# A decoder layer on eight cores: keys and values of the first half kept in DRAM, four buffers for its final adds, and modulation, slots and transposes moved

## What was changed

- `FIRST_BLOCKS`: the third and fourth of the first modulation blocks go to banks 0 and 1, so they no longer wait for VectorE to empty the first two.
- Slots: at the start slot 2 counts as used last, so the next v blocks go to slots 0 and 1; the first three up blocks may use all three slots.
- The pieces of modulation blocks 20 to 23 start 16 groups later (a group is half a cell of the up stage), two per group over eight groups in place of four over four.
- Keys and values of the first half are stored to DRAM, head by head, and loaded in the second half in place of being computed again.
- The second half's mixing weights go to `kvgT[:, 0]`, loaded and masked during the first half's up stage.
- The first half's final adds have four buffers, and a piece is loaded two ahead; so in the second half, which keeps three.
- In the out stage the transposes of the first four rows (`turn_rows`) stand one part earlier on TensorE, and are taken one row earlier on ScalarE and VectorE.

```diff
-        for kt in range(nk512):
+        for kt in range(2 * blk, nk512):
             yield "keys", h, kt
             yield "values", h, kt
...
-               **{20 + i: (GROUP0["up"] + 16 + 16 * i, 4, 6) for i in range(4)}}
+               **{20 + i: (GROUP0["up"] + 32 + 16 * i, 2, 12) for i in range(4)}}
...
-        two = tag[:2] in beside or (tag[:2] == ("up", 0) and tag[2] <= 11)
+        two = tag[:2] in beside or (tag[:2] == ("up", 0) and 3 <= tag[2] <= 11)
         last = {x: n for n, x in enumerate(slots)}
+        last[2] = max(last[2], 9)
         slots.append(min(range(2 if two else 3), key=lambda x: last[x]))
...
+    keys_d = nc.dram_tensor("keys_scr", [16, 128, NT], BF16).ap()
+    values_d = nc.dram_tensor("values_scr", [16, 128, 8 * 129], BF16).ap()
...
-    WmT = scr[:, 0:2048].rearrange("p (g q) -> p g q", g=16)
+    WmT = [w.rearrange("p (g q) -> p g q", g=16) for w in (scr[:, 0:2048], kvgT[:, 0, :])]
...
-    x1p = ([xtr[:, 8192:10240].bitcast(F32), scr[:, 10240:12288].bitcast(F32)],
+    x1p = ([xtr[:, 8192:10240].bitcast(F32), scr[:, 10240:12288].bitcast(F32), kvgT[:, 1, :].bitcast(F32), scr[:, 8192:10240].bitcast(F32)],
            [kvgT[:, 0, :].bitcast(F32), kvgT[:, 1, :].bitcast(F32), kpe_dup[:, :].bitcast(F32)])
...
-                for j in FIRST_BLOCKS[p]:
-                    bank = ring.take()
+                for i, j in enumerate(FIRST_BLOCKS[p]):
+                    bank = banks[i - 2] if i >= 2 else ring.take()
...
-                    if kb % 4 == 0:
+                    if blk == 1 and kb == 0:
+                        e.wait_ge(*keys_in[hd].at(h))
+                    elif kb % 4 == 0 and kb // 4 >= 2 * blk:
                         e.wait_ge(*dve_t.at("keys", blk, h, kb // 4))
...
                 part(2, n)
-                part(3, n)
                 if n in (5, 6):
                     turn_rows(blk, 0, n - 5)
+                part(3, n)
...
-                if n in (5, 6):
-                    turn_rows(blk, 0, n - 5)
+                if n in (4, 5):
+                    turn_rows(blk, 0, n - 4)
...
         def mixing_weights(blk):
             if blk == 1:
-                e.wait_ge(*dve_e.at("final", 0, 15))
-            e.dma_start(out=WmT, in_=wsT_d).then_inc(*wm_in.inc(blk))
+                e.wait_ge(*group.at("ada", 23))
+            e.dma_start(out=WmT[blk], in_=wsT_d).then_inc(*wm_in.inc(blk))
...
-            elif tag == ("u", 1, 0):
+            elif tag == ("up", 0, 20):
                 mixing_weights(1)
+            elif tag == ("up", 0, 21):
                 mixing_mask(1)
...
             e.dma_start(out=x1_rows(blk, k), in_=x1p[blk][k % nb]).then_inc(*out_st[k % nb].inc(blk, k))
-            if k + nb < 2 * NTT:
-                x1_load(blk, k + nb)
+            if 0 <= k - nb + 2 < 2 * NTT - nb:
+                x1_load(blk, k + 2)
...
+            for h in range(16):
+                keys, values = KV[h % 2][0][:, 0:NT], KV[h % 2][1][:, 0:8, :]
+                kept = values_d[h].rearrange("p (k d) -> p k d", k=8)
+                if blk == 0:
+                    e.wait_ge(*dve_t.at("keys", 0, h, 1))
...
+                    e.dma_start(out=keys_d[h], in_=keys).then_inc(*keys_out[h % 2].inc(h))
+                    e.wait_ge(*act_t.at("values", 0, h, 1))
+                    e.dma_start(out=kept, in_=values).then_inc(*values_out[h % 2].inc(h))
+                else:
...
+                        e.wait_ge(*group.at("attended", 1, h - 2, 1))
+                        e.wait_ge(*keys_in[h % 2].at(h - 2))
+                        e.wait_ge(*values_in[h % 2].at(h - 2))
+                    e.dma_start(out=keys, in_=keys_d[h]).then_inc(*keys_in[h % 2].inc(h))
+                    e.dma_start(out=values, in_=kept).then_inc(*values_in[h % 2].inc(h))
...
-                for k in range(2):
+                for k in range(3):
                     x1_load(0, k)
+                e.wait_ge(*dve_d.at("gate", 0, 3, NTT - 1))
+                x1_load(0, 3)
```

More of the change, by code:

```diff
@@ L301, in program @@
         [dsig("%s%d" % (n, b)) for b in range(2)] for n in ("h1_stored", "h1_loaded", "x1_stored", "gate2_loaded"))
-    x1_in, out_st = ([dsig("%s%d" % (n, b)) for b in range(3)] for n in ("x1_loaded", "out_stored"))
+    x1_in, out_st = ([dsig("%s%d" % (n, b)) for b in range(4)] for n in ("x1_loaded", "out_stored"))
     w_in = [dsig("weights%d_loaded" % i) for i in range(3)]
+    keys_out, values_out, keys_in, values_in = (
+        [dsig("%s%d" % (n, b)) for b in range(2)] for n in ("keys_stored", "values_stored", "keys_loaded", "values_loaded"))
     loads = load_order()
@@ L451, in first_columns @@
                     for n in range(6):
+                        if kc == 0:
+                            open_bank(banks[n])
                         ins = e.matmul(banks[n].ap, lhsT=hT[:, n, kc, :], rhs=wv[:, kc, :], start=(kc == 0), stop=(kc == KC - 1))
@@ L478, in mix @@
                     ins = e.matmul(out[:, k * 128:(k + 1) * 128], lhsT=A3[:, n, g * 128:(g + 1) * 128],
-                                   rhs=WmT[:, g, :], start=True, stop=True)
+                                   rhs=WmT[blk][:, g, :], start=True, stop=True)
                 ins.then_inc(*group.inc("mix", blk, n, q4))
@@ L493, in v_stage @@
                             for k in range(4):
-                                ins = e.matmul(out[:, k * 128:(k + 1) * 128], lhsT=ones[:, :], rhs=WmT[:, q4 * 4 + k, :], start=True, stop=True)
+                                ins = e.matmul(out[:, k * 128:(k + 1) * 128], lhsT=ones[:, :], rhs=WmT[blk][:, q4 * 4 + k, :], start=True, stop=True)
                             ins.then_inc(*group.inc("colsum", blk, q4))
@@ L666, in attention @@
                         open_bank(banks[1])
-                    if kb % 4 == 0:
+                    if blk == 1 and kb == 0:
+                        e.wait_ge(*values_in[hd].at(h))
+                    elif kb % 4 == 0 and kb // 4 >= 2 * blk:
                         e.wait_ge(*act_t.at("values", blk, h, kb // 4))
@@ L940, in attention @@
                 elif what == "values":
-                    if h >= 2 and t == 0:
+                    if h >= 2 and t == 2 * blk:
                         e.wait_ge(*group.at("attended", blk, h - 2, 1))
+                        if blk == 0:
+                            e.wait_ge(*values_out[h % 2].at(h - 2))
                     e.wait_ge(*group.at("values", blk, h, t))
@@ L1303, in attention @@
                 elif what == "keys":
+                    if blk == 0 and h >= 2 and t == 0:
+                        e.wait_ge(*keys_out[hd].at(h - 2))
                     e.wait_ge(*group.at("keys", blk, h, t))
@@ L1456, in mixing_weights @@
             if blk == 1:
-                e.wait_ge(*dve_e.at("final", 0, 15))
-            e.dma_start(out=WmT, in_=wsT_d).then_inc(*wm_in.inc(blk))
+                e.wait_ge(*group.at("ada", 23))
+            e.dma_start(out=WmT[blk], in_=wsT_d).then_inc(*wm_in.inc(blk))
         def mixing_mask(blk):
             e.wait_ge(*wm_in.at(blk))
-            e.affine_select(out=WmT, in_=WmT, pattern=[[0, 16], [1, 128]], compare_op=ALU.is_ge, fill=0.0, base=0,
+            e.affine_select(out=WmT[blk], in_=WmT[blk], pattern=[[0, 16], [1, 128]], compare_op=ALU.is_ge, fill=0.0, base=0,
                             channel_multiplier=-1).then_inc(*pool_w.inc("mask", blk))
@@ L1564, in sync_program @@
             e.dma_start(out=posi, in_=pos_d[:, blk * NT:(blk + 1) * NT].partition_broadcast(128)).then_inc(*pos_in.inc(blk))
+            for h in range(16):
+                keys, values = KV[h % 2][0][:, 0:NT], KV[h % 2][1][:, 0:8, :]
+                kept = values_d[h].rearrange("p (k d) -> p k d", k=8)
+                if blk == 0:
+                    e.wait_ge(*dve_t.at("keys", 0, h, 1))
+                    if h >= 2:
+                        e.wait_ge(*keys_out[h % 2].at(h - 2))
+                        e.wait_ge(*values_out[h % 2].at(h - 2))
+                    e.dma_start(out=keys_d[h], in_=keys).then_inc(*keys_out[h % 2].inc(h))
+                    e.wait_ge(*act_t.at("values", 0, h, 1))
+                    e.dma_start(out=kept, in_=values).then_inc(*values_out[h % 2].inc(h))
+                else:
+                    e.wait_ge(*keys_out[h % 2].at(h))
+                    e.wait_ge(*values_out[h % 2].at(h))
+                    if h < 2:
+                        e.wait_ge(*pool_t.at("ones", 1, 1))
+                    else:
+                        e.wait_ge(*group.at("attended", 1, h - 2, 1))
[3 more added lines that the diff above has]
+                    e.dma_start(out=values, in_=kept).then_inc(*values_in[h % 2].inc(h))
             e.wait_ge(*group.at("nope", blk, 15, 1))
@@ L1604, in sync_program @@
             e.wait_ge(*x1_out[b].at(1, 6 + b))
+        e.wait_ge(*out_st[3].at(0, 15))
         for b, k in ((1, 13), (2, 14), (0, 15)):
```

## The computation

```python
# per sequence: S = 2048 positions, D = 2048, 16 heads, D_FF = 5632
mod = silu(c) @ w_ada + b_ada                      # 6 x 2048: shift, scale, gate of both sub-layers
h = rmsnorm(x) * (1 + scale1) + shift1
u, v, q_lat, kv_lat, k_pe, g_a, g_b = split(h @ w_in)
v = layernorm(gelu(v))                             # chunks of 128 positions, 16 channel groups
y_a = (gelu(u) * (einsum('bnpgd,gqp->bnqgd', v, w_s * tril) + b_s)) @ w_branch_a
q = rmsnorm(q_lat) @ w_uq                          # 128 + 64 (rotary) per head
k_nope, v_h = split(rmsnorm(kv_lat) @ w_ukv)       # 128 + 128 per head
y_b = causal_softmax_attention(q, [k_nope, rope(k_pe)], v_h) @ w_branch_b
x = x + gate1 * rmsnorm((sigmoid(g_a) * y_a + sigmoid(g_b) * y_b) @ w_out)
h = rmsnorm(x) * (1 + scale2) + shift2
gate_h, val_h = split(causal_conv3(h @ w_up))
x = x + gate2 * rmsnorm((silu(gate_h) * val_h) @ w_down)
```

## Where the time went without the edit

| | before |
|---|---|
| time, median of 3 runs (lowest to highest) | 4658.62 us (4649.96 to 4764.86) |
| profiled execution: its own time, its span | 4659.27 us, 4657.7 us |
| spans of the eight cores | 4626.8 to 4657.7 us |
| TensorE matmuls busy | 4215.8 us (91%) |
| VectorE, ScalarE, GpSimd busy | 1751.5, 1452.2, 113.0 us |

### Profiler output for the unedited kernel

One profiled execution on the slowest core, in us unless ns is written; L12 is line 12 of the kernel. 1 busy time (PEld: TensorE's weight loads), 2 busy tenths in 40 slices (PEclk: granted clock), 3 DMA queues, 4 the chain that ended last, 5 costly groups with the idle time before them and its releaser, 6 DMA issues.

```text
span 4657.7 us, 63150 instructions; the slowest of 8 cores (4626.8 to 4657.7 us)
## 1 busy us (share of the span) xinstructions
PE 4215.8 (91%) x23034; PEld 2058.2 (44%) x23034; DVE 1751.5 (38%) x3401; ACT 1452.2 (31%) x2688; POOL 113.0 (2%) x209
## 2 busy tenths in 40 slices
PE   1699998899975779999994999999999999999997
PEld 1344445544432334444442444566644444444443
DVE  1033447743344555540012301434222555555102
ACT  2232333410242334430032101566601444444101
POOL 0000000000000000000000000000000000000000
PEclk9799999999988889999997999999999999999998
DMA  9735843466464343333475333111233643343445
GB/s 187 133 69 108 165 88 67 74 129 115 118 133 75 73 90 75 71 73 77 100 178 121 73 73 66 22 22 27 65 73 75 188 82 73 75 84 66 82 102 145
DMA packets 46442, 432.18 MB, mean 93 GB/s; under 512 B 5152, under 2 KB 5184, under 8 KB 19136
## 3 DMA queue, kind: packets, MB, share of 16 engines
q0 software_dynamic: 25488, 328.22, 38.0%
q1 hardware_dynamic: 20656, 99.93, 6.8%
HBM read 718.57 MB, written 37.77 MB: 162 GB/s over the span
## 4 chain that ended last, share of the span: by engine, by line
PE 80%; DMA 12%; DVE 4%; issue 2%; ACT 1%; SPq 0%; DVEq 0%; POOL 0%; ACTq 0%; POOLq 0%
PE ps L747 24%; PE ps L766 12%; PE ps L548 9%; PE ps L537 9%; PE ps L515 5%; DMA sb_wslot<-w_ada 4%; PE ps L697 3%; PE ps L671 3%; PE ps L466 3%; PE ps L656 3%; PE ps L657 2%; DMA sb_mrg<-x 2%; DMA out<-sb_scr 2%; PE ps L583 1%; PE ps L612 1%
## 5 line engine op out<-in xcount | busy, mean ns | idle before, releaser
L747 PE MATMUL ps<-sb_mrg,sb_wslot 128*128 128x512 bf16 x5632 | 1232.5, 382 | 20.2 <-DMA sb_wslot<-w_up 18.8
L747 PEld LDWEIGHTS ps<-sb_mrg,sb_wslot 128*128 128x128 bf16 x5632 | 554.7, 99 | 694.6 <-issue 41.2
L548 PE MATMUL ps<-sb_big,sb_wslot 128*128 128x512 bf16 x2048 | 464.4, 380 | 7.1 <-DVE sb_mrg L1218 7.1
L537 PE MATMUL ps<-sb_big,sb_wslot 128*128 128x512 bf16 x2048 | 462.9, 379 | 0.0
L766 PE MATMUL ps<-sb_wslot,sb_big 128*128 128x512 bf16 x2048 | 460.8, 379 | 0.0
L548 PEld LDWEIGHTS ps<-sb_big,sb_wslot 128*128 128x128 bf16 x2048 | 200.7, 98 | 250.0 <-issue 9.5
L766 PEld LDWEIGHTS ps<-sb_wslot,sb_big 128*128 128x128 bf16 x2048 | 200.4, 98 | 241.6
L537 PEld LDWEIGHTS ps<-sb_big,sb_wslot 128*128 128x128 bf16 x2048 | 200.0, 98 | 237.4
L1395 DVE SCALAR_TENSOR_TENSOR sb_xtr<-sb_xtr,sb_cols 128x512 f32<-128x512 f32 x240 | 180.4, 752 | 301.3 <-ACT sb_xtr L998 296.1
L897 ACT ACTIVATE sb_scr<-ps 128x512 f32<-128x512 f32 x128 | 76.5, 598 | 693.2 <-PE ps L537 679.8
L997 ACT ACTIVATE sb_xtr<-ps 128x512 f32<-128x512 f32 x240 | 143.6, 598 | 434.0 <-PE ps L747 432.7
(11 more groups left out here) (235 smaller groups left out, 4524.2 us busy)
## 6 DMA issues: line engine op xcount, KB each, us to landing
sb_wslot<-w_up POOLq DMA_DIRECT2D x44, 2048.0 KB, 12.8
sb_wslot<-w_ada POOLq DMA_DIRECT2D x24, 2048.0 KB, 26.9
sb_wslot<-w_down POOLq DMA_DIRECT2D x28, 1408.0 KB, 9.4
sb_wslot<-w_uv POOLq DMA_DIRECT2D x16, 2048.0 KB, 16.0
sb_wslot<-w_ag POOLq DMA_DIRECT2D x16, 2048.0 KB, 14.1
sb_wslot<-w_bg POOLq DMA_DIRECT2D x16, 2048.0 KB, 14.4
sb_scr<-x SPq DMA_DIRECT2D x24, 1024.0 KB, 6.7
sb_wslot<-w_out POOLq DMA_DIRECT2D x8, 2048.0 KB, 13.6
```

The source lines that it names most:

```text
L537: ins = e.matmul(pg, lhsT=wv[:, kc, 256 + oc * 128:256 + (oc + 1) * 128], rhs=h[:, :, kc, :], start=(kc == 0), stop=(kc == KC - 1))
L548: ins = e.matmul(py, lhsT=wv[:, g, oc * 128:(oc + 1) * 128], rhs=src, start=(g == 0), stop=(g == 15))
L747: ins = e.matmul(out, lhsT=wv[:, kc, c0:c0 + 128], rhs=mrg[:, kc, t * 512:(t + 1) * 512], start=(kc == 0), stop=(kc == KC - 1))
```

## Expected

Taken as bound by TensorE, busy 4215.8 of 4657.7 us; gains where it idles or does dropped work: 90 - 15 + 15 + 61 + 35 + 20 + 17 = 223 us, so 4435 us, range 4400 to 4495.

## On the chip

The kernel now needs 3.9% less time.

The changed kernel takes 4471.6 us (4471.61 and 4471.93) against 4649.96 to 4658.62 us of the kernel before: a ratio of 0.9608, 95% interval 0.958 to 0.9636. In its three further runs, as in some runs of every kernel here, a die ran at a lower granted clock (0.81 to 0.93 in place of 0.98) and the time was longer (4692 to 5217 us); no comparison takes in such runs. The profiled execution took 4471.61 us, its span is 4470.1 us, the spans of the eight cores are 4456.4 to 4470.1 us.

The account below looks back on a forecast made before the run.

Parts of the forecast that it names:

- this 90 us: First half's up projection: later, more widely spread modulation pieces remove TensorE's stalls of 49.5 and 49.0 us; 90 us off.
- 15 off for VectorE running short and for transfers landing together: First half's up projection: VectorE gets about as much per cell as TensorE needs, two transfers land together; 15 us given back.
- The column sums: Second half: weights in their own buffer and four buffers remove the 61.5 us wait for the mask; 61 us off.
- Keys and values: Second half: first half's keys and values not computed again, 39.7 us of matmuls; counted as 35 us off.
- The start: Start: another slot removes the 17.5 us w_uv wait and modulation blocks start a little earlier; 20 us off.
- The first up blocks: Up projection: a third slot takes most of the 18.8 us wait for w_up; 15 us off.
- The end: Last 93 us: a load issued one piece later no longer holds up the next store; 17 us off.

## Afterwards

### Why the time fell by 188 us, and where the forecast of 223 was off

The main cause: the partial sums of the last four modulation blocks, in the first half's up projection, were asked for before their weights had landed, and TensorE stood still at each of the four totals, 98.5 us in all. VectorE, which makes the partial sums and works through its program in order, stood waiting for those four blocks of w_ada (waits of VectorE in that stretch, before: us in all, times, longest):

```profile
DVE sb_kpe_dup L1039 <- DMA sb_wslot<-w_ada: 48.8, 2, 24.8
DVE sb_kvgT L1039 <- DMA sb_wslot<-w_ada: 47.0, 2, 24.5
```

After, VectorE has no such wait in the stretch. Started eight cells later and spread over twice as many groups, the partial sums cost TensorE no wait. How much the later start and the spread do each was not tried. With the old table of these pieces alone put back, TensorE's wait was 103.6 us again, VectorE's wait for w_ada 99.2 us, and the kernel took 4575.6 us against 4471.6. The forecast gave this 90 us and took 15 off for VectorE running short and for transfers landing together; of that came no more than 4.0 us of waits for w_up. The stretch, before and after (us, busy us and count of TensorE, its weight loads, VectorE, ScalarE and GpSimd, granted clock, DMA share, GB/s):

```profile
1341.25:2061.36 720.11, 615.86 (x2818) 280.49 (x2817) 395.00 (x852) 266.22 (x436) 14.39 (x28) 0.92 0.39 75
```

```profile
1333.07:1946.15 613.08, 603.34 (x2818) 275.22 (x2817) 398.56 (x860) 270.57 (x441) 16.59 (x29) 0.99 0.46 85
```

It became 107 us shorter, of which 94.6 us are idle time (104.3 before, 9.7 after). The rest, 12.5 us, is busy time of the same matmuls: the granted clock over the stretch was 0.92 before, when TensorE had stood still four times for some 25 us, and 0.99 after (1.00 is the level of 2.4 GHz). Before, the chain of waits has 160 matmuls of the up projection at 34.55 us ahead of the first stop and at 36.78 behind it.

The column sums, which TensorE makes of the second half's mixing weights: before, they waited 61.5 us for GpSimd's mask on these weights, which were loaded after the first half's last final add, and the forecast took the whole wait off. The mask was one thing that came after the final adds; the load of the biases is another, and the group constants that VectorE makes of them hold the banks that TensorE needs next. The wait became 21.3 us, now for these constants, the stretch 39.4 us shorter. This step failed because it followed the named releaser, GpSimd's mask, and not what else waits for the same event. Four buffers, which the forecast credited together with the weights, brought most of it: over the eight cores the wait had a mean of 56.1 us before, 48.5 with the early weights and two buffers, and 19.0 with four, and with two the kernel took 27 us more in its fastest run (4498.7 us).

Keys and values: the forecast took a third of the busy time of their lines, 39.7 us, and called it 35. The second half's attention became 22.1 us shorter; no other part of the change lies in that stretch, and no run put this part back. This is a term mis-sized. A matmul's busy time runs into that of the next one: sixteen of 128 x 512 take 3.45 us in the chain of waits, 0.216 us each, where the lines show 0.38 as the mean of one. Over the attention, TensorE's union of busy time fell by 29.1 us (403.9 to 374.8), and its idle time rose by 6.9 (10.7 to 17.6), in waits for ScalarE's and VectorE's results, which the dropped matmuls seem to have filled. The Trainium skill (TensorE: Matmul & The Clock Gate, Wait — 56ns, not 53.3ns?) gives 215.7 ns from start to start for 512 columns and 55.6 ns for 128 at the full clock; the trace agrees (215.6 for 512, and 56 in the median between the starts of the 128-column matmuls that are left), and an estimate by that page, 64 of the one and 256 of the other, is 28.0 us. The loads did no harm: a head's keys landed in 2.6 us, its values in 2.9 (medians), and TensorE's waits in that stretch name neither. The first half's stretch up to branch b became 4.2 us longer on the two cores compared but 1.3 us in the mean of the eight, whose spread is 7 us; whether the stores of keys and values cost anything there was not tried.

The start: the forecast gave 20 us, since a wait of 17.5 us for weights of v goes and the modulation blocks start earlier. The wait went, and 2.7 us were gained: the earlier modulation blocks were not a gain but a cost. The two modulation blocks freed earlier loaded beside the rows of x, whose last was scaled 24 us later (119 in place of 95 us), and with it came all that follows. With those two put back to their old banks and the new slots kept, the long run of u matmuls began 15.1 us earlier, at 288.8 us, and the kernel took 4464.0 us in its fastest run.

The first up blocks: the forecast gave 15 us for a third slot, which should take away most of a wait of 18.8 us for weights of up. That wait fell to some 6, but the transposes that were moved ahead used part of the gain up, which the forecast had left out of the sum. With them TensorE ended the out projection a little sooner against the load of the last row of x; two weight transfers were issued ahead of that load, which then took 21 us in place of some 6.5, and the transposes that need it waited 40 to 47 us on the eight cores in place of 16 to 23. The first half's stretch of branch b and out, up to the third cell of up, still gained 9.7 us; the second half's, which has no new slot, lost 8.6. With the old order of the transposes put back the kernel took 4455.9 to 4463.2 us against 4471.6, and in the mean of the eight cores that stretch of the first half was 372.8 us, against 379.6 in the changed kernel and 385.6 before. So the slot was worth an estimated 13 us, near the forecast, and the step that failed is the term left out.

The end: 17 us were forecast for loading each piece of the final adds one piece later, 20.3 came, and the last matmul is 13 us from the end in place of 33. This part was not put back by itself.

So the forecast was right in direction and range, 4435 against 4471.6 us, by terms that went both ways. Against the 187.6 us of the spans it had 17 us too much at the start, 22 at the column sums and 13 at the keys, and left out losses of 13.5 us (4.2 in the first half up to branch b, 0.7 in the second half's latents, 8.6 in its out projection); it had 27 us too little for the modulation sums and the up slot together (116.7 in place of 90) and 3 at the end. That the time lies in the stated range of 4400 to 4495 us owes something to luck: without the 27 us that the forecast had too little, the other errors would have put it near 4498.

### What to carry to other kernels

When a wait is taken away, look for everything else that hangs on the same event: behind the mask stood the biases, and a third of the wait came back under another name. Size dropped matmuls by their distance from start to start, not by busy time, and less still where they filled waits. A transfer that is issued sooner is not free while transfers bind: ask which one it now stands in front of.

### What the runs showed of the hardware that was not expected

A load of 1 MB issued 1.4 us behind the second of two 2 MB transfers from another queue took 21.07 us; issued 1.9 us ahead of the first of them it took 6.8 us. So 14.3 us in the landing hung on 6.7 us in the issue, and it went the same way on all eight cores and in both halves (18.4 to 22.4 us behind the two, 5.9 to 8.2 ahead of them). One row issued 0.2 us ahead of the first transfer landed in 5.9 us, one issued 0.2 us behind the second in 22.4.

The sixteen final adds took longer with the same two buffers, 153 us in place of 146 on the same core, in the kernel in which TensorE no longer waited for the mask.
